# Norms of attention's queries and keys beside the delta rule's first chunk, and the delta queries' norm folded into the output norm

**Profiler page.** The page is one execution under the profiler, slowest core; times in us unless marked ns, Lnnn a source line. Parts: engine busy times, 40 slices in busy tenths (PEclk is TensorE's granted clock), DMA queues, the critical chain, the costliest instruction groups (busy, mean ns, idle before and its releaser), DMA issues. The chain is left out here.

```text
span 1384.4 us, 20194 instructions
## 1 busy us (share of the span) xinstructions
PE 1240.2 (90%) x8278; PEld 1023.9 (74%) x8278; DVE 866.4 (63%) x1214; ACT 482.6 (35%) x825; POOL 244.6 (18%) x136
## 2 busy tenths in 40 slices
PE   5999999999968989986999999999972579999898
PEld 4677777888647877875888888887641478899787
DVE  5366873761057666227986865594989869466821
ACT  5234336232326673113243221233734321322500
POOL 2222222221013420003221121222320410000000
PEclk9999999999979999998999999999995679999999
DMA  6322121330130031431233252621200000030423
GB/s 203 47 46 47 42 54 46 110 106 31 66 110 1 2 107 62 152 107 31 92 107 94 73 136 53 195 56 46 76 31 1 1 1 2 2 123 1 167 84 114
DMA packets 117555, 97.76 MB, mean 71 GB/s; under 512 B 37016, under 2 KB 102680, under 8 KB 117336
## 3 DMA queue, kind: packets, MB, share of 16 engines
q1 hardware_dynamic: 103832, 77.46, 19.0%
q10 hardware_dynamic: 13632, 19.01, 4.3%
HBM read 70.24 MB, written 24.51 MB: 68 GB/s over the span
## 5 line engine op out<-in xcount | busy, mean ns | idle before, releaser
L178 PE MATMUL banks<-xt_lo,w_hi 128*128 128x512 f32 x816 | 322.1, 395 | 6.0 <-POOL w_lo L529 6.0
L179 PE MATMUL banks<-xt_hi,w_lo 128*128 128x512 f32 x816 | 318.7, 391 | 0.0
L180 PE MATMUL banks<-xt_hi,w_hi 128*128 128x512 f32 x816 | 318.7, 391 | 0.0
L529 POOL TENSOR_TENSOR w_lo<-features,w_hi 128x1024 fp32r<-128x1024 f32 x55 | 148.2, 2696 | 486.5 <-ACT w_hi L539 486.5
L178 PEld LDWEIGHTS banks<-xt_lo,w_hi 128*128 128x128 f32 x816 | 153.8, 189 | 41.2 <-POOL w_lo L529 6.4
L180 PEld LDWEIGHTS banks<-xt_hi,w_hi 128*128 128x128 f32 x816 | 153.7, 188 | 32.7
L179 PEld LDWEIGHTS banks<-xt_hi,w_lo 128*128 128x128 f32 x816 | 153.8, 189 | 31.3
L588 ACT ACTIVATE temporaries<-banks 128x1024 f32<-128x1024 f32 x47 | 56.0, 1192 | 304.7 <-PE banks L180 294.4
L307 PE MATMUL banks<-temporaries,features 128*128 128x128 f32 x256 | 39.0, 318 | 27.3 <-DVE temporaries L284 27.3
L539 ACT ACTIVATE w_hi<-features 128x1024 fp32r<-128x1024 f32 x55 | 57.8, 1054 | 2.0 <-PEq L203 1.0
L307 PEld LDWEIGHTS banks<-temporaries,features 128*128 128x128 f32 x256 | 36.3, 227 | 30.1 <-DVE temporaries L284 30.1
(11 more groups left out here) (525 smaller groups left out, 2474.3 us busy)
## 6 DMA issues: line engine op xcount, KB each, us to landing
features<-in_even_w_in SPq DMA_DIRECT2D x26, 512.0 KB, 4.2
features<-in_odd_w_in SPq DMA_DIRECT2D x25, 512.0 KB, 4.9
features<-in_x SPq DMA_DIRECT2D x8, 512.0 KB, 8.4
even_gates<-temporaries ACTq DMA_DIRECT2D x8, 512.0 KB, 2.7
features<-even_gates SPq DMA_DIRECT2D x8, 512.0 KB, 9.1
features<-in_even_w_out SPq DMA_DIRECT2D x8, 512.0 KB, 4.0
temporaries<-in_x SPq DMA_DIRECT2D x8, 512.0 KB, 4.8
h_between_layers<-features SPq DMA_DIRECT2D x8, 512.0 KB, 2.9
```

Source lines behind the costliest of these rows:

```text
L178: nc.tensor.matmul(out, w[0], x[1], start=start, stop=False)
L179: nc.tensor.matmul(out, w[1], x[0], start=False, stop=False)
L180: return nc.tensor.matmul(out, w[0], x[0], start=False, stop=stop)
L529: nc.gpsimd.tensor_tensor(wl[n % 2], wr[n % NW], wh[n % 2].bitcast(F32), ALU.subtract).then_inc(low, 1)
```

**Timings so far.**

| what | us |
|---|---|
| median of 3 executions (lowest, highest) | 1386.97 (1382.35, 1388.22) |
| the profiled execution's own time | 1386.18 |
| its span in the trace | 1384.4 |
| TensorE (PE) busy, whole span | 1240.2 (90%) |
| VectorE (DVE) busy, whole span | 866.4 (63%) |
| ScalarE (ACT) busy, whole span | 482.6 (35%) |

**Computes.**

```python
def rms_norm(x, gain):
    y = xf * lax.rsqrt(jnp.mean(xf * xf, axis=-1, keepdims=True) + RMS_EPS)
    return (y * gain.astype(F32)).astype(x.dtype)

def l2norm(x):
    return x * lax.rsqrt(jnp.sum(x * x, axis=-1, keepdims=True) + L2_EPS)

def gated_delta_rule(q, k, v, beta_logit, alpha_logit, a_log, dt_bias):
    q = l2norm(q) * (Dh ** -0.5)
    k = l2norm(k)
    ...
    def step(S, inp):
        u_i, w_i, qk_i, qg_i, kt_i, gl_i = inp
        v_new = u_i - jnp.einsum('bhcd,bhde->bhce', w_i, S)
        o = jnp.einsum('bhcd,bhde->bhce', qg_i, S) + jnp.einsum('bhij,bhje->bhie', qk_i, v_new)
        S = S * gl_i[..., None, None] + jnp.einsum('bhcd,bhce->bhde', kt_i, v_new)
        return S, o

def sliding_window_attention(q, k, v, q_gain, k_gain, sinks, band_bias):
    q = rms_norm(q.astype(F32), q_gain) * (Dh ** -0.5)
    k = rms_norm(k.astype(F32), k_gain)
    ...
    m = jnp.maximum(jnp.max(s, axis=-1, keepdims=True), sink)
    p = jnp.exp(s - m)
    p = p / (jnp.sum(p, axis=-1, keepdims=True) + jnp.exp(sink - m))
    o = jnp.einsum('bnhgqk,bnkhd->bnqhgd', p, vw)

def even_layer(...):
    p = rms_norm(x, norm_g) @ w_in
    ...
    o_a = rms_norm(o_a, out_norm) * jax.nn.silu(z_a)
    o_b = o_b * jax.nn.silu(z_b)
    return x + concat(o_a, o_b) @ w_out
```

**Modification.**

`norm_blocks` is gone. `swa_norms` does the five items of attention in the block of attention and the delta rule, its pieces at places -30 to 9 of the order. Attention's pieces are issued 19 places later (`late`), with waits for the normed keys and queries. The delta rule works on queries that are not normed. `q_sums` makes their sums of squares beside the input projection, and `delta_norm` adds them, times 128 * 128 * 1e-6, to the sums of squares of the output ahead of the root.

```diff
-def norm_blocks(co, tag, items, params, fetch=(), ahead=(), late=None, expand=None):
...
+def swa_norms(co, queries, key, gains, loads, later):
+    items = [(x, gains[0]) for x in queries] + [(key, gains[1])]
+    N = len(items)
+    scale, eps = (co.at(A_CST + C_PARAM + i, (1,)) for i in range(2))
+    pairs = co.pairs_r
+    paired, squared, summed, rooted, inverted, high_r, low_r, spread, normed, key_in, value_in, gates_in, other_in, expanded = (co.sem(f"eq_{x}") for x in (
+        "paired", "squared", "summed", "rooted", "inverted", "high_r", "low_r", "spread", "normed", "key_in", "value_in", "gates_in", "other_in", "expanded"))
+    order = [N - 1] + list(range(N - 1))
+    def sync(sp):
+        yield -30
+        sp.dma_start(*loads[0]).then_inc(key_in, 16)
+        sp.dma_start(*loads[1]).then_inc(value_in, 16)
+        for load in loads[2:]:
+            sp.dma_start(*load).then_inc(gates_in, 16)
+        for load in later:
+            sp.dma_start(*load).then_inc(other_in, 16)
+        yield 200
+        sp.wait_ge(gates_in, 16 * len(loads[2:]))
+        sp.wait_ge(other_in, 16 * len(later))
+    def scalar(act):
+        yield -30
+        for n, (x, _) in enumerate(items):
+            if n == 3:
+                yield -5.5
+            if n >= 3:
+                act.wait_ge(summed, n - 2)
+            if x is key:
+                act.wait_ge(key_in, 16)
+            nc.scalar.activation(sq[n % 3], x, ACT.Square).then_inc(squared, 1)
+        yield -1
+        act.wait_ge(summed, N)
+        nc.scalar.activation(rows, co.ps[:, 4, 0:Q], ACT.Sqrt, bias=eps, scale=scale).then_inc(rooted, 1)
+        yield 0.8
+        act.wait_ge(inverted, 1)
+        for q, (_, of) in enumerate(quarters):
+            nc.scalar.activation(high[:, of], rows, ACT.Copy, scale=own_quarter[:, q:q + 1]).then_inc(high_r, 1)
+    def tensor(pe):
+        for n in range(N):
+            yield -5.5 if n < 3 else -2.8
+            pe.wait_ge(squared, n + 1)
+            for own, of in quarters:
+                last = nc.tensor.matmul(co.ps[own, 4, 0:Q], co.at(A_CST + C_SUM2 + R - 1 - 2 * n, (R,)), sq[n % 3][:, of], start=n == 0, stop=n == N - 1)
+            last.then_inc(summed, 1)
+        for i, n in enumerate(order):
+            yield (1.5, 2.5, 4.5, 6, 8)[i]
+            if i == 0:
+                pe.wait_ge(paired, 1)
+                pe.wait_ge(low_r, 4)
+            if i >= 2:
+                pe.wait_ge(normed, i - 1)
+            for h in range(2):
+                out = co.ps[:, 4 + 2 * (i % 2) + h, :]
+                nc.tensor.matmul(out, pairs[:, n, :], low[:, hs[h]], start=True, stop=False)
+                last = nc.tensor.matmul(out, pairs[:, n, :], high[:, hs[h]], start=False, stop=True)
+            last.then_inc(spread, 1)
+    def vector(dve):
+        yield -30
+        by_head_of(co, co.gc_by_head, co.gc_rows).then_inc(expanded, 1)
+        nc.vector.tensor_copy(pairs.rearrange("p i (m c) -> p (i m) c", c=64), bc(co.at(A_CST + C_ROW, (10,)), 64)).then_inc(paired, 1)
+        yield 0.5
+        dve.wait_ge(rooted, 1)
+        nc.vector.reciprocal(rows, rows).then_inc(inverted, 1)
+        yield 1.5
+        dve.wait_ge(inverted, 1)
+        for q, (_, of) in enumerate(quarters):
+            dve.wait_ge(high_r, q + 1)
+            nc.vector.scalar_tensor_tensor(low[:, of], rows, own_quarter[:, q:q + 1], high[:, of].bitcast(F32), ALU.mult, ALU.subtract).then_inc(low_r, 1)
+        for i, n in enumerate(order):
+            yield (2, 4.2, 5.5, 7.5, 9)[i]
+            x, gain = items[n]
+            dve.wait_ge(spread, i + 1)
+            v = x.rearrange("p (h t) -> p h t", h=2)
+            nc.vector.scalar_tensor_tensor(v, v, gain, co.ps[:, 4 + 2 * (i % 2):6 + 2 * (i % 2), :], ALU.mult, ALU.mult).then_inc(normed, 1)
+    return dict(sync=sync, scalar=scalar, tensor=tensor, vector=vector, key_normed=(normed, 1), all_normed=(normed, N), value_in=(value_in, 16), gates_in=(gates_in, 16 * len(loads[2:])),
+                expanded=(expanded, 1))
...
+    before = program["tensor"]
+    def tensor(pe):
+        yield 19.4
+        pe.wait_ge(co.q_kept, 1)
+        yield from before(pe)
+    program["scalar"], program["tensor"] = scalar, tensor
...
+def q_sums(co):
+    nc = co.nc
+    q, Q, N = co.at(A_F[0], (HG, T)), T // 4, 2 * HG
+    sq = co.at(A_T + 3356, (T // 2,))
+    squared, summed, kept = (co.sem(f"gdq_{x}") for x in ("squared", "summed", "kept"))
+    def scalar(act):
+        for n in range(N):
+            h, t = n // 2, n % 2
+            yield 15 + 0.45 * n
+            act.wait_ge(co.finished, HG + h + 1)
+            if n:
+                act.wait_ge(summed, n)
+            nc.scalar.activation(sq, q[:, h, 512 * t:512 * t + 512], ACT.Square).then_inc(squared, 1)
+    def tensor(pe):
+        for n in range(N):
+            h, t = n // 2, n % 2
+            yield 15.4 + 0.45 * n
+            pe.wait_ge(squared, n + 1)
+            for i in range(2):
+                own = slice(32 * (2 * t + i), 32 * (2 * t + i) + 32)
+                last = nc.tensor.matmul(co.ps[own, 7, 0:Q], co.at(A_CST + C_SUM + 31 - h, (32,)), sq[:, Q * i:Q * i + Q], start=h == 0, stop=h == HG - 1)
+            last.then_inc(summed, 1)
+    def vector(dve):
+        yield 19.2
+        dve.wait_ge(summed, N)
+        nc.vector.tensor_copy(co.q_squares, co.ps[:, 7, 0:Q]).then_inc(kept, 1)
+    co.q_kept = kept
+    return dict(scalar=scalar, tensor=tensor, vector=vector)
+def gdn_state(co, expanded):
...
+                if c < 0:
+                    pe.wait_ge(*expanded)
...
-def swa_attend(co, sinks, zb, ahead):
+def swa_attend(co, sinks, zb, ahead, norms, late):
...
@@ -1401,10 +1440,11 @@
     def sync(sp):
         yield -9
         for h in range(2):
-            sp.dma_start(kd[64 * h:64 * h + 64, 1 - h, 64:], kb[64 - 64 * h:128 - 64 * h, :]).then_inc(moved, 16)
-        for h in range(2):
             slid = co.skew.rearrange("(b h) z -> h b z", h=2)[h][:, 63:63 + 64 * 191].rearrange("b (q x) -> q b x", x=191)
             sp.dma_start(bias[64 * h:64 * h + 64, :, :], slid[:, :, 0:P]).then_inc(biased, 16)
+        sp.wait_ge(*norms["key_normed"])
+        for h in range(2):
+            sp.dma_start(kd[64 * h:64 * h + 64, 1 - h, 64:], kb[64 - 64 * h:128 - 64 * h, :]).then_inc(moved, 16)
         sp.wait_ge(moved, 32)
...
-            yield 10 * n + 2
+            yield late + 10 * n + 2
...
-        yield -9
+        yield late - 9
         pe.wait_ge(padded, 1)
+        pe.wait_ge(*norms["value_in"])
+        pe.wait_ge(*norms["all_normed"])
...
         link = Chain(dve, dch)
-        yield -9
+        yield late - 9
+        dve.wait_ge(*norms["key_normed"])
...
                 dve.wait_ge(mixed, n)
+                if n == 1:
+                    dve.wait_ge(*norms["gates_in"])
...
-    scale, eps = (co.at(A_CST + C_PARAM + 2 + i, (1,)) for i in range(2))
...
-        act.wait_ge(summed, N)
-        nc.scalar.activation(rows, co.ps[:, 6, 0:Q], ACT.Sqrt, bias=eps, scale=scale).then_inc(rooted, 1)
+        act.wait_ge(joined, 1)
+        nc.scalar.activation(rows, rows, ACT.Sqrt, bias=co.at(co.eps_at[HEAD * RMS_EPS * L2_EPS], (1,)), scale=1.0 / HEAD).then_inc(rooted, 1)
...
+        yield 7.5
+        dve.wait_ge(summed, N)
+        nc.vector.scalar_tensor_tensor(rows, co.q_squares, HEAD * HEAD * RMS_EPS, co.ps[:, 6, 0:Q], ALU.mult, ALU.add).then_inc(joined, 1)
...
-    co.pairs_r = co.rounded("pairs", A_T + 3072, (5, P))
-    co.eps_at = {RMS_EPS: A_MISC + 568, GN_EPS: A_MISC + 569, 128 * L2_EPS: A_MISC + 570, 64 * RMS_EPS: A_MISC + 571}
+    co.pairs_r = co.rounded("pairs", A_BIG + 13504, (5, P))
+    co.q_squares = co.at(A_T + 3600, (T // 4,))
+    co.eps_at = {RMS_EPS: A_MISC + 568, GN_EPS: A_MISC + 569, 128 * L2_EPS: A_MISC + 570, 64 * RMS_EPS: A_MISC + 571, HEAD * RMS_EPS * L2_EPS: A_MISC + 572}
...
-            beside=together(bias_beside(co, a["rel_bias"], s5_early(co, a)), gdn_front(co, a["gdn_a_log"][0], a["gdn_dt_bias"][0]), gdn_invert(co)))
-    norm_blocks(co, "eq", [(x_, 64, qn, None) for x_ in qb] + [(kb, 64, kn, None)] + [(x_, 128, 1.0, None) for x_ in q], 0, late=(kb, kvb[0]), expand=(co.gc_by_head, co.gc_rows),
-                fetch=[(vb, kvb[1])] + [(zb[b], zg[WB + b]) for b in range(WB)] + [(za[b], zg[b]) for b in range(WB)])
+            beside=together(bias_beside(co, a["rel_bias"], s5_early(co, a)), gdn_front(co, a["gdn_a_log"][0], a["gdn_dt_bias"][0]), q_sums(co), gdn_invert(co)))
     w_in = [co.sem(f"eout_w{k}", kept=True) for k in range(3)]
     w_ahead = [(co.at(A_F[3] + 1024 * k, (D,)), a["even_w_out"][0][W + k * P:W + (k + 1) * P, :], sem) for k, sem in enumerate(w_in)]
-    side_by_side(co, swa_attend(co, a["swa_sinks"][0], co.at(A_F[6], (WB, T)), w_ahead), gdn_state(co))
+    cleared = clearing(co, at=-20)
+    norms = swa_norms(co, qb, kb, (qn, kn), [(kb, kvb[0]), (vb, kvb[1])] + [(zb[b], zg[WB + b]) for b in range(WB)], [(za[b], zg[b]) for b in range(WB)])
```

(49 more changed lines are left out.)

**Estimate beforehand.** The prediction took attention, waiting for all five norms, to end the stage after the projection, and PE to be full in the projection. It summed 1387 - 3 + 4, less a microsecond for one barrier, to 1387 us, range 1377 to 1396.

**Outcome.** Run time stayed within half a per cent, up by 0.34%.

| kernel | median us (lowest, highest, runs) | ratio to before, 95% interval | span of the profiled execution |
|---|---|---|---|
| before | 1387.13 (1382.35, 1392.28, 20) | | 1384.4 |
| after | 1390.59 (1386.51, 1397.21, 20) | 1.0034 [1.0024, 1.0045] | 1389.2 |

The change makes the kernel 0.34% slower, 4.7 us by the ratio and 3.5 by the medians. The time lies inside the range, 3.6 us above the likeliest value.

The account below looks back on a forecast made before the run.

Parts of the forecast that it names:

- the price of the sums: Input projection, where PE is full: 16 more matmuls of 256 columns, 8 times 0.5, cost 4 us more.
- The stage ends 3 us earlier: Stage from the end of the input projection to the last gate: its end comes 3 us earlier.
- one more for a barrier: Whole kernel: one barrier takes a microsecond off the sum.
- attention's first scores 2 us later than before: Start of attention: first scores at 414 to 415 us, some 2 us later than before.
- the norms' chain: Norms ahead of attention: reciprocal from 386 us, rounded rows to 390, spreading and gains to 405.
- the first slots lose less to a low clock: Attention's first slots: the same scores take 1.96 us against 3.18 before, as less is lost to a low clock.
- the last two steps of attention: End of attention, with the delta rule no longer beside it: 10 us each instead of 11.3.
- Attention ends the stage and waits for all five norms: Stage after the projection: attention, not the delta rule, ends it, waits for all five norms and stands two slots late.
- Clearly faster if the norms fit into idle time, 1378 us: First two slots: norms fit idle PE and VectorE time, first scores at 406, time 1378 us; chance of faster 0.22.

**Why the prediction was right on the time and wrong in three steps.**

**The main cause of the loss.** The change pays for the delta queries' norm with sums of squares inside the input projection, where TensorE is full: 16 small matmuls in 8 groups, each group behind a square on ScalarE. From the evacuation of column block 15 to the last one the projection took 118.97 us in the kernel before and 127.82 after. With the sums and their wait taken out of the changed kernel it took 119.07 us, and the median fell from 1390.59 to 1383.42 us. TensorE did not wait for the finished sums in the changed kernel, so the sums themselves are the loss and not that wait. With the sums and the wait added to the kernel before, it became 0.45% slower. The stage behind the projection got 3.5 us shorter (140.06 to 136.59). Whether the rest of the change alone makes the kernel faster is not settled: without the sums the ratio to before was 0.9989 [0.9975, 1.0004].

**The step that failed: the price of the sums.** The prediction said 8 groups of two matmuls at 0.5 us, so 4 us. It was 8.9, and has four parts, which add up to 9.0:
- Eight groups at 0.78 us, 6.3 us. The 488 ns that it was worked out from are the mean of one record of the profile, and a matmul of this kind leaves two (32 records for 16 matmuls). They held no price for changing between such matmuls and the projection's. With 32 columns in place of 256 a group still cost 0.41 us, so about half is a fixed price. The Trainium skill says on its page "TensorEngine Tiling (Array Packing)", under Key Properties, that changing the tiling mode drains TensorE. By that rule a fixed price per group is to be expected, since the sums use 32 columns of the array and the projection 128. The trace agrees: the group starts 0.09 us late and the matmul behind it takes 0.10 more to the next. That the change of width is the whole of the fixed price was not shown: the sums are also plain f32 matmuls where the projection's work on rounded values.
- A wait of 2.34 us of TensorE for the first square, which ScalarE issues behind a DMA wait of 10.25 us. The prediction did not look at where ScalarE stands at that place of the order. With that square issued earlier the wait and the low clock behind it were gone, the projection was 3.9 us shorter and the median 1388.12.
- About 1.5 us of low clock behind this wait. The kernel before with the sums had the same 2.34 us wait, kept the upper clock, and was 1.5 us quicker through the projection.
- Less about 1.1 us: ahead of 313.6 us the kernel before has an idle time of 1.10 us on TensorE that is gone after. Both kernels without the sums have it too (0.96 and 1.20 us), and none of those with the sums does. What causes it was not tried.

**"The stage ends 3 us earlier", and one more for a barrier: near, by wrong steps.** Together it was 3.5. The prediction had attention's first scores 2 us later than before, counted from the projection's end. They came 2.4 us sooner (38.6 against 41.0 us after the last evacuation). It had put the norms' chain too late: counted from that evacuation the reciprocal started at 12.0 us and not at 14.2, and the last gain was done at 30.5 and not at 33.2. Right was that the first slots lose less to a low clock: the first scores took 1.96 us and not 3.18, and from their start to the first exponentials it was 5.1 us against 6.4. It had the last two steps of attention at 10 us instead of 11.3. They took 10.96 and 9.86. But it missed that the slots with both branches change too: attention was moved by 19 places, not 20, so every engine issues the two branches in another order, and a slot went from 11.3 to 11.55 us. The first long slot took 12.6 where 11.3 stood, and with the five norms left out it still did. From the first to the last exponentials it was 75.5 us against 75.3, no gain at all. That the order of issue is what lengthened them was argued from the places and not tried.

**"Attention ends the stage and waits for all five norms": right, and it is why so large a change brings so little.** The delta rule starts its first chunk 10 us after the last evacuation instead of 44, but it is not what ends the stage: its last matmuls start at 491.80 us and attention's at 510.75. With the five norms left out, the first scores came 10.4 us sooner and the kernel took 1379.53 us. The norms are beside the first chunk in the order of issue, and in line with attention in time. TensorE waits 4.94 us for the rounded rows before the first spreading, and 2.38 us for the last normed query before it turns attention's values.

**"Clearly faster if the norms fit into idle time, 1378 us":** it did not come, for the same reason.

The forecast of 1387 us, against 1390.6, held because the range, 1377 to 1396, was wide enough for a term that was wrong by 5 us. That the price of the sums did no harm to it is luck.

**What to carry to other kernels.**

Work moved into a stage where one engine is full costs that engine the whole of its slot, the changeover between kinds of matmul included: measure the distance between the neighbours on both sides, not the length of a record. Before a piece is put at a place of an engine's order, look at where the engine that feeds it stands then, above all whether it sits behind a DMA. And ask which branch ends the stage: giving the other one an early start moves nothing, and work that the ending branch waits for is not hidden by standing beside something.

When a piece is taken out as an experiment, its waits have to go too: the first kernel without the sums kept one, stalled 2.92 us at it, and would have acquitted the sums.

**What the runs showed of the hardware.**

- TensorE's clock after a short wait differs between kernels with the same instructions around it. Behind an idle time of 2.34 us in the same place, the first 128x256 group took 1.07 us in the changed kernel and 0.63 in the kernel before with the sums; the lower level cost 1.5 us once and nothing the other time. The 16 transposes behind an idle time of 2.38 us took 1.94 us in one kernel and 3.50 in another. Between two pieces of the same work in the projection, 1.10 us of idle time left the granted clock at 1.00 and 0.96 us in another kernel was followed by 0.50.
- A group of two matmuls on 32 columns of the array, between matmuls on 128, cost 0.78 us with 256 columns of data and 0.41 us with 32, so about 0.36 us of it (an estimate from these two) does not depend on the length.
